# Gate and x0 projections as plain fp32 matmuls inside the spectral stage of a hybrid attention and Hyena layer

**Profile.** One profiled execution on the slowest core, in us unless ns is written; L12 is line 12 of the kernel. 1 busy time (PEld: TensorE's weight loads), 2 busy tenths in 40 slices (PEclk: granted clock), 3 DMA queues, 4 the chain that ended last, 5 costly groups with the idle time before them and its releaser, 6 DMA issues. The chain is left out here.

```text
span 1148.6 us, 13293 instructions; the slowest of 8 cores (1134.8 to 1148.6 us)
## 1 busy us (share of the span) xinstructions
PE 905.2 (79%) x5170; PEld 725.4 (63%) x5170; DVE 770.3 (67%) x910; ACT 420.2 (37%) x616; POOL 495.0 (43%) x236
## 2 busy tenths in 40 slices
PE   5668469999987765357989979389876769999895
PEld 1123137888863322137989979348765769999895
DVE  5769779895654999948256795647767258888102
ACT  0378543211112211005212344415543447666332
POOL 0136611010000777721311458613254729888583
PEclk9897859999997888667989999769988979999898
DMA  6975633110003100017456885102243416666461
GB/s 177 310 255 157 195 128 110 37 37 19 1 1 128 43 23 0 0 29 237 122 157 209 278 254 160 47 21 73 89 151 92 143 63 178 185 182 185 129 183 54
DMA packets 51367, 139.06 MB, mean 121 GB/s; under 512 B 6173, under 2 KB 10789, under 8 KB 49191
## 3 DMA queue, kind: packets, MB, share of 16 engines
q1 hardware_dynamic: 38375, 113.96, 32.7%
q10 hardware_dynamic: 12930, 24.27, 7.1%
HBM read 129.67 MB, written 5.77 MB: 118 GB/s over the span
## 5 line engine op out<-in xcount | busy, mean ns | idle before, releaser
L1027 POOL TENSOR_TENSOR ring_w_lo<-ring_w_raw,ring_w_hi 128x1024 fp32r<-128x1024 f32 x80 | 194.2, 2436 | 78.0 <-ACT ring_w_hi L1022 77.7
L1027 POOL TENSOR_TENSOR loc_w_lo<-loc_w_raw,loc_w_hi 128x1024 fp32r<-128x1024 f32 x32 | 80.4, 2521 | 129.0 <-ACT loc_w_hi L1022 128.8
L1022 ACT ACTIVATE ring_w_hi<-ring_w_raw 128x1024 fp32r<-128x1024 f32 x80 | 84.4, 1057 | 76.3 <-DMA ring_w_raw<-in_w_down 36.3
L134 PE MATMUL hyin_acc<-hyin_act_hi,hyin_w_hi 128*128 128x512 f32 x256 | 100.8, 394 | 10.3 <-DVE hyin_act_lo L695 10.3
L134 PE MATMUL up_acc<-ffn_hi,ring_w_hi 128*128 128x258 f32 x352 | 100.8, 286 | 7.1 <-DVE ffn_lo L2015 5.6
L135 PE MATMUL hyin_acc<-hyin_act_lo,hyin_w_hi 128*128 128x512 f32 x256 | 100.3, 392 | 0.0
L136 PE MATMUL hyin_acc<-hyin_act_hi,hyin_w_lo 128*128 128x512 f32 x256 | 100.2, 392 | 0.0
L136 PE MATMUL up_acc<-ffn_hi,ring_w_lo 128*128 128x258 f32 x352 | 99.3, 282 | 0.0
L135 PE MATMUL up_acc<-ffn_lo,ring_w_hi 128*128 128x258 f32 x352 | 99.2, 282 | 0.0
L134 PE MATMUL loc_acc<-loc_win_hi,loc_w_hi 128*128 128x260 f32 (+1 forms) x256 | 80.2, 313 | 15.7 <-POOL loc_w_lo L1027 9.8
L1337 DVE SCALAR_TENSOR_TENSOR loc_wm_and_sum<-loc_wm_and_sum,cond 128x512 f32<-128x512 f32 x56 | 62.7, 1119 | 39.5 <-DMA loc_wm_and_sum<-in_w_mod 35.7
(11 more groups left out here) (362 smaller groups left out, 2663.4 us busy)
## 6 DMA issues: line engine op xcount, KB each, us to landing
ring_w_raw<-in_w_up SPq DMA_DIRECT2D x44, 512.0 KB, 3.8
loc_w_raw<-in_w_in SPq DMA_DIRECT2D x32, 512.0 KB, 5.2
loc_wm_and_sum<-in_w_mod ACTq DMA_DIRECT2D x64, 256.0 KB, 4.4
ring_w_raw<-in_w_down SPq DMA_DIRECT2D x22, 512.0 KB, 3.7
filt_wm<-in_w_mod SPq DMA_DIRECT2D x8, 1024.0 KB, 19.5
filt_xs<-in_x SPq DMA_DIRECT2D x8, 1024.0 KB, 14.3
ring_w_raw<-in_w_merge SPq DMA_DIRECT2D x14, 512.0 KB, 3.7
u<-in_x SPq DMA_DIRECT2D x6, 1024.0 KB, 5.3
```

Source lines behind the costliest of these rows:

```text
L134: nc.tensor.matmul(out, w_hi, x_hi, start=first, stop=False)
L1022: self.nc.scalar.activation(self.hi[:, slot, :, :], self.raw[:, slot, :, :] if there is None else there, ACT.Copy).then_inc(self.hi_done, 1)
L1027: self.nc.gpsimd.tensor_tensor(self.lo[:, slot, :, :], self.raw[:, slot, :, :] if there is None else there, self.hi[:, slot, :, :].bitcast ...
```

**Old kernel.**

| | us |
|---|---|
| time, median of three | 1150.95 |
| profiled execution, span of the slowest core | 1148.6 |
| PE / DVE / ACT / POOL busy | 905.2 / 770.3 / 420.2 / 495.0 |
| spectral stage: first transform's matmuls start / last start | 352.7 / 468.1 |
| local stage: first product starts / last product starts | 525.6 / 725.5 |
| first and last copy of a q chunk start | 640.4 / 652.8 |
| DVE waits for pieces of modulation weights (L1337) | 35.7 |

**Task.**

```python
h = modulate(rmsnorm(x, norm_mix_pre), sh_mix, sc_mix)
q, k, v, hy, gl = split_proj(h @ w_in + b_in)        # 1024 -> 3*512 + 3*512 + 2*1024
y_na = neighbourhood_attention(axial_rope(q), axial_rope(k), v, q, k_c, v_c, rpb)
x0, x1, v = jnp.split(dwconv(hy, conv_w, conv_b), 3, axis=-1)
y_hy = x0 * long_conv(x1 * v, k_circ, skip)          # by FFT over the whole sequence
g_na, g_hy = jnp.split(jax.nn.sigmoid(gl), 2, axis=-1)
x = x + g_mix * rmsnorm((g_na * (y_na @ w_o_na) + g_hy * (y_hy @ w_o_hy)) @ w_out, norm_mix_post)
# then a gated ConvFFN of the same pattern: up, convolution, down
```

**Change tried.** The x0 and gate projections (4 and 16 chunks) leave the local stage. The spectral stage loads the core's own 260 tokens and 20 chunks of weights, modulates the tokens in fp32 and multiplies with plain fp32 matmuls: one chunk between the even and the odd matmuls of transforms 1 to 16, four behind the last. The sums of the transforms have two pairs of banks instead of three. In the local stage the 64 pieces are spread over the 26 jobs left, the x0 convolution runs ahead of them, and the q partners are fetched behind the last job. Some tensors are placed elsewhere in SBUF.

```diff
 def hyena_phase(nc, core):
-    PAIRS = 3
+    PAIRS = 2
+    NQ = REACH
+    WQ, QB = 2, 2
+    columns = [("x0", n) for n in range(KH)] + [("gate", n) for n in range(2 * KD)]
...
+        def columns_after(n):
+            return range(n, len(columns)) if n == len(work) - 1 else range(0)
+        def columns_between(n):
+            return range(max(n - 1, 0), n)
...   # sync
-            for i in range(3, HALVES):
-                sp.wait_ge(spec_mm, 2 * made["half", i - 3])
-                sp.dma_start(kc[:, i % 3, :, :], ...)
+            for j in range(WQ):
+                load_columns(j)
+            for n, (kind, i) in enumerate(work):
+                if kind == "half" and i + 3 < HALVES:
+                    sp.wait_ge(spec_mm, 2 * (n + 1))
+                    sp.dma_start(kc[:, i % 3, :, :], d["kc"][i + 3]...)
+                for j in (*columns_between(n), *columns_after(n)):
+                    if j + WQ < len(columns):
+                        load_columns(j + WQ)
...   # tensor, in spectrum(n, src), between r = 0 and r = 1
+                    if r:
+                        for j in columns_between(n):
+                            if j == QB - 1:
+                                pe.wait_ge(own_scaled, KD)
+                            project(j)
...
+            def project(j):
+                pe.wait_ge(w_own_in[j % WQ], 16 * (j // WQ) + 16)
+                if j >= QB:
+                    pe.wait_ge(own_out, j - QB + 1)
+                for k in range(KD):
+                    if j == 0:
+                        pe.wait_ge(own_done, k + 1)
+                    last = nc.tensor.matmul(own[:, j % QB, 0:NQ], w_own[:, j % WQ, k, :], x_own[:, k, :], start=(k == 0), stop=(k == KD - 1))
+                last.then_inc(own_mm, 1)
+            pe.wait_ge(pick_in, 16)
+            nc.tensor.matmul(own[:, QB - 1, 0:near], pick[:, 0, :], core.rs[:, ds(REACH_AT, near)], start=True, stop=True)
+            nc.tensor.matmul(own[:, QB - 1, near:NQ], pick[:, 1, :], core.rs[:, 0:NQ - near], start=True, stop=True).then_inc(spread, 1)
...   # scalar
+            act.dma_start(pick[:, :, :], d["pick"][:, 0:2, :]).then_inc(pick_in, 16)
+            act.dma_start(x_own[:, :, :], d["xw"][:, :, ds(REACH_AT, NQ)]...).then_inc(own_in, 16)
...   # behind the copy of the even sums of transform n
+                if n == 0:
+                    act.wait_ge(cols, 3)
+                    for k in range(KD):
+                        act.wait_ge(own_scaled, k + 1)
+                        nc.scalar.activation(x_own[:, k, :], x_own[:, k, :], ACT.Identity, bias=col[:, 1, k:k + 1]).then_inc(own_done, 1)
+                for j in (*columns_between(n), *columns_after(n)):
+                    own_columns(j)      # x0_proj: Identity with bias; gates: Sigmoid with bias
...   # vector, ahead of spectrum(0, ...)
+            dve.wait_ge(own_in, 16)
+            dve.wait_ge(spread, 1)
+            dve.wait_ge(cols, 3)
+            for k in range(KD):
+                nc.vector.scalar_tensor_tensor(x_own[:, k, :], x_own[:, k, :], col[:, 0, k:k + 1], own[:, QB - 1, 0:NQ], ALU.mult, ALU.mult
+                                               ).then_inc(own_scaled, 1)
...
 def local_phase(nc, core):
-        jobs = ([("k", ...)] + [("v", ...)] + [("q", ...)] + [("x0", n) for n in range(KH)] + [("gate", n) for n in range(2 * KD)])
+        jobs = ([("k", ...)] + [("v", ...)] + [("q", ...)])
-        pieces = {j: range(2 * j - 2, min(2 * j, PIECES)) for j in range(1, PIECES // 2 + 1)}
-        sums_at = {KD // 2 * (g + 2): g for g in range(GROUPS)}
+        at_job = [PIECES * max(j - 1, 0) // (len(jobs) - 2) for j in range(len(jobs))]
+        pieces = {j: range(at_job[j - 1], at_job[j]) for j in range(1, len(jobs))}
...   # scalar
-                if j == first_of["x0"]:
-                    act.wait_ge(evac, j)
-                    act.wait_ge(rotated, KH)
-                    partners(q_partner, q, qp_in)
...   # scalar, behind all jobs
+            act.wait_ge(evac, len(jobs))
+            act.wait_ge(rotated, KH)
+            partners(q_partner, q, qp_in)
...   # vector
+            for n in range(KH):
+                x0_conv(n)
             for j, (kind, n) in enumerate(jobs):
                 if 2 <= j < 2 + KH:
                     rotate(j - 2)
-                if kind == "x0":
-                    x0_conv(n)
                 for m in pieces.get(j, ()):
                     weigh(m)
```

More of the change, by code:

```diff
@@ L791, in hyena_phase @@
         u_own = core.u_own
+        x_own, w_own = sb("x_own", [P, KD, NQ]), sb("w_own", [P, WQ, KD, P])
+        pick, col = sb("pick", [P, 2, P]), sb("col", [P, 3, KD])
+        own = ps("own", [P, QB, BANK])
         flip = ps("flip", [P, 2, D_HYENA])
@@ L800, in hyena_phase @@
             sem(n) for n in ("firsts", "firsts_out", "corr_step", "inv_mm", "scaled", "y_done"))
+        pick_in, own_in, cols, spread, own_scaled, own_done, own_mm, own_out = (
+            sem(n) for n in ("pick_in", "own_in", "cols", "spread", "own_scaled", "own_done", "own_mm", "own_out"))
+        w_own_in = [sem(f"w_own_in{b}") for b in range(WQ)]
         block_ctx = ExitStack()
@@ L826, in _, with load_columns @@
                 sp.dma_start(ends[j:j + 1, 1, :], d["kc"][BLOCKS + 1 - j, 0, 0:1, :] if j else d["kc_next"]).then_inc(ends_in, 16)
-            for i in range(3, HALVES):
-                sp.wait_ge(spec_mm, 2 * made["half", i - 3])
-                sp.dma_start(kc[:, i % 3, :, :], d["kc"][i].rearrange("s p c -> p s c")).then_inc(kc_in[i % 3], 16)
+            def load_columns(j):
+                kind, m = columns[j]
+                if j >= WQ:
+                    sp.wait_ge(own_mm, j - WQ + 1)
+                sp.dma_start(w_own[:, j % WQ, :, :], d["w_in"][(X00 if kind == "x0" else GATE0) + m]).then_inc(w_own_in[j % WQ], 16)
+            for j in range(WQ):
[3 more added lines that the diff above has]
+                    sp.wait_ge(spec_mm, 2 * (n + 1))
+                    sp.dma_start(kc[:, i % 3, :, :], d["kc"][i + 3].rearrange("s p c -> p s c")).then_inc(kc_in[i % 3], 16)
+                for j in (*columns_between(n), *columns_after(n)):
+                    if j + WQ < len(columns):
+                        load_columns(j + WQ)
         @block.tensor
@@ L850, in _ @@
             last.then_inc(firsts, 1)
+            pe.wait_ge(pick_in, 16)
+            near = HALF_WIN - REACH_AT
+            nc.tensor.matmul(own[:, QB - 1, 0:near], pick[:, 0, :], core.rs[:, ds(REACH_AT, near)], start=True, stop=True)
+            nc.tensor.matmul(own[:, QB - 1, near:NQ], pick[:, 1, :], core.rs[:, 0:NQ - near], start=True, stop=True).then_inc(spread, 1)
             pe.wait_ge(dft_in, 16)
@@ L870, in _ @@
                     spectrum(n, ut[:, step % 2, :, :])
+                for j in columns_after(n):
+                    project(j)
             pe.wait_ge(const_in, 32)
@@ L886, in _, with own_columns @@
         def _(act):
+            def own_columns(j):
+                kind, m = columns[j]
+                act.wait_ge(own_mm, j + 1)
+                if kind == "x0":
+                    nc.scalar.activation(core.x0_proj[:, m, :], own[:, j % QB, 0:NQ], ACT.Identity,
+                                         bias=vec[:, VEC["b_in"] + X00 + m:VEC["b_in"] + X00 + m + 1]).then_inc(own_out, 1)
+                else:
+                    nc.scalar.activation(core.gates[:, m, :], own[:, j % QB, 1:LOCAL + 1], ACT.Sigmoid,
+                                         bias=vec[:, VEC["b_in"] + GATE0 + m:VEC["b_in"] + GATE0 + m + 1]).then_inc(own_out, 1)
+            act.dma_start(pick[:, :, :], d["pick"][:, 0:2, :]).then_inc(pick_in, 16)
+            act.dma_start(x_own[:, :, :], d["xw"][:, :, ds(REACH_AT, NQ)].rearrange("k p t -> p k t")).then_inc(own_in, 16)
             act.wait_ge(firsts, 1)
@@ L913, in spectrum @@
                 tt(dst[:, 1:FT:2, :], even[:, n % 2, :, :], odd, ALU.subtract).then_inc(spec_done, 1)
+            nc.vector.tensor_scalar(col[:, 2, :], core.mod[:, SC_MIX:SC_MIX + KD, 0], 1.0, None, ALU.add).then_inc(cols, 1)
+            nc.vector.tensor_copy(col[:, 1, :], core.mod[:, SH_MIX:SH_MIX + KD, 0]).then_inc(cols, 1)
+            dve.wait_ge(cols, 2)
+            nc.vector.tensor_tensor(col[:, 0, :], col[:, 2, :], vec[:, VEC["mix_pre"]:VEC["mix_pre"] + KD], ALU.mult).then_inc(cols, 1)
+            dve.wait_ge(own_in, 16)
[4 more added lines that the diff above has]
+                                               ).then_inc(own_scaled, 1)
             spectrum(0, spec_d[:, 0, :, :])
@@ L1051, in local_phase @@
         wm, mod_sum = wm_and_sum[:, 0:WM, :], wm_and_sum[:, WM:, :]
-        x0_proj = sb("x0_proj", [P, 2, NQ])
+        x0 = sb("x0", [P, KH, LOCAL])
         q_rot = core.raw["q_rot"]
@@ L1062, in local_phase @@
         k, v = kv[:, 0:KH * WIN].rearrange("p (c t) -> p c t", t=WIN), kv[:, KH * WIN:].rearrange("p (t c) -> p t c", c=D_ATTN)
-        kx, q, gates = core.raw["kx"], core.raw["q"], core.gates
```

(51 more changed lines are left out.)

**Effect.** The kernel now needs 0.68% more time.

The changed kernel takes 1162.06 us, the kernel before beside it 1152.53 us (medians of 20 runs each). In some runs a die's cores are granted a lower clock and take longer; the ratio, the 1160.0 us of the changed kernel's other 13 runs and all times further down leave such runs or cores out. The ratio is 1.0068, with a 95% interval from 1.0044 to 1.0092: slower by about 8 us. 1128 us were forecast.

The account below looks back on a forecast made before the run. VectorE was taken to set the spectral stage's pace, and the arrival and weighing of the 64 modulation pieces the local stage's. From 1151 us, 37 won locally and 14 added spectrally gave 1128 us, range 1108 to 1148.

Parts of the forecast that it names:

- The stage ends near 690 instead of 727: 37 us won.: Local stage: twenty chunks removed, 64 modulation pieces at 1.4 to 1.8 us each end at 675, then the q partners; 37 us won.
- The spectral stage, forecast 14 us longer: Spectral stage: waits and lower clock cost perhaps 8 us, loading and scaling own tokens about 6 us; 14 us in all.
- The strongest way to slower: Spectral stage: TensorE stays at half clock, eight steps add 116 us, kernel about 1230 us; slower overall had chance 0.08.
- The exposed tail: Local stage's end: q partners, once hidden, stand open; about 6 us of DMA and three passes, less than 3.4 us each.
- The four last chunks of the new products: Behind the spectral transforms: 14 us of products fit where TensorE did nothing from 470 to 490 us.

**Why the prediction was wrong.**

The main cause: the change also moved the sums over the modulation weights. TensorE forms the sum of a group of eight weighed pieces by eight small products; they stood four jobs (chunks of the local stage) behind the load of the group's last pieces, and now stand one job behind. TensorE stood eight times in front of them, 49.4 us a core where the kernel before had 3.2. The changed kernel took 1160.0 us (the median of the 13 runs that the ratio uses). With its sums three jobs behind and nothing else changed, it took 1122.2 and 1127.3 us, where the kernel before took 1152.8. With the sums one job behind in the kernel before and nothing else changed, that kernel went from 1152.4 to 1200.8 us (the slowest of four cores).

Point by point:

- **The step that failed: "The stage ends near 690 instead of 727: 37 us won."** It let the 64 pieces of modulation weights run at 1.4 to 1.8 us each, their way through four buffers, and had no term for TensorE's wait for their sums. They ran at 2.2 us: 140.5 us from the first to the last, where the forecast had 105. A piece is issued only when a job ends, a job could not end while TensorE waited for the sum, and the sum needed pieces issued one job of 2.9 us before, which are weighed only after 3.5 us of DMA and their turn on VectorE. The local stage with its tail (first local product to the first main product of attention) shrank by 6.7 us (229.5 to 222.8). With the sums three jobs behind it shrank by 41.8 us (to 187.7), and the pieces took 104.0 us, 1.6 us each. So the 37 us were sound for the pieces' own pace; the new place of the sums was overlooked in the diff.
- **The spectral stage, forecast 14 us longer, was 11.1 us longer.** The forecast named 6 us for loading and scaling the core's own tokens and 8 us for waits between the engines and stretches at the lower clock. The first part is larger: VectorE waited 16.0 us for the own tokens' DMA and scaled them for 3.3 us (core 0), and its first combination of a transform began 26.1 us behind the last Hyena input product instead of 17.7, medians over eight cores. The second is smaller: from VectorE's first combination to its last it took 125.9 us instead of 121.7. With one eighth of the new products the stage lost only 3 us of 195.3 (four cores). TensorE fits a chunk of 3.7 us into every transform beside VectorE's pace, as forecast.
- **The strongest way to slower, half clock through the spectral stage, did not come.** The granted clock there was 0.95 to 1.00 from 370 to 510 us (core 0). Slower it became by another way that the prediction did not have.
- **The exposed tail was real, but one of its terms was not.** From the last local product to the first main product of attention it is 44.1 us instead of 30.8. The last pieces, weighed until 7.4 us behind the last local product, their sum and three passes over q stand there in the open. The forecast had 6 us of DMA for the q partners (copies of q with its blocks of 32 rows exchanged, for the rotation) there too; VectorE waited for them on no core. The passes took 1.24 us each, not the 3.4 us they took before, beside GpSimd's splits of weights. In the kernel before with the sums one job behind, where GpSimd stood idle at that time (core 1), they took 1.24 us as well.
- **The four last chunks of the new products, behind the transforms,** filled a gap, as forecast: TensorE's wait ahead of the inverse transform fell from 28.1 to 6.5 us (core 0).
- **Attention grew by 3.1 us**, from its first main product to the first merge product. That was not foreseen. Every kernel with the change has it, wherever its sums stand (89.0 to 90.0 us on cores 0 to 3, against 87.4 in the kernel before and 86.1 in that kernel with its sums one job behind), so it does not come from the sums; no run isolates what it comes from.

The Trainium skill, "TensorE: Matmul & The Clock Gate", section "Step-by-step: what each phase is for", says that matmuls stay in program order and that only weight loads are pulled ahead. The trace agrees: in the changed kernel products whose weights had long been split stood behind the eight small ones for 50.3 us. "DMA: Bandwidth & Descriptors", section "Rules for kernel authors", of the Trainium skill advises to issue a DMA early and to wait on its semaphore late. Three jobs instead of one between the load of a group's last pieces and the wait for their sum is that rule, with VectorE's weighing in between, and here it is worth about 35 us: 1160.0 us against 1124.7, the mean of the two runs with three jobs.

"Perfetto Trace Analysis", section "Optimization Strategy", of the Trainium skill reads a gap that repeats on the engine that should be full as a possible want of buffers. Here it was not that: the buffers for pieces and sums stayed as they were, four and two, and most of the gap went (49.4 to 16.4 us) when the wait alone was moved.

**What to carry to other kernels.**

When a loop is cut shorter, look at every piece of work that was hung into it by job number: the distance between the issue of a load and the wait for its result is counted in jobs, but it must cover a time. A wait on the engine whose progress triggers the next loads closes a ring, and its cost then shows on several engines at once with none of them full, as here with TensorE at 11.9 to 17.2 of 20 us. Price a change by that ring as well as by each engine's own load, and read the whole diff, also where it only seems to renumber.

**What the runs showed of the hardware.**

Eight fp32 products of 128x128 by 260 columns took 3.67 us at a granted clock of 1.00. The 24 fp32r products that stood for them in the local stage of the kernel before, 0.12 us apart, took 3.10 us. Plain fp32 thus cost TensorE about a fifth more here. It spares ScalarE and GpSimd the split of the weights: ScalarE's busy time went from 420.2 to 402.2 us, GpSimd's from 495.0 to 444.2 (the slowest cores).

Filling the idle time of TensorE in the spectral stage raised its granted clock: from 390 to 450 us it was 0.80 to 0.91 in the kernel before, 1.00 on all cores in the changed one, and 0.80 to 0.84 on four cores when seven eighths of the new products were left out. What the higher clock gave back was not measured apart. In the local stage of the changed kernel, with eight waits of 2.8 to 12.0 us, the granted clock was 0.74 to 0.91 (core 0, 610 to 710 us). Behind the wait of 12.0 us the products ran at first at the lower of the clock's two levels, 0.21 us apart, and then at the full one, 0.12 us apart.

GpSimd's work slowed VectorE's: a pass over 128x1040 elements took 3.4 us on VectorE while GpSimd split weights, and 1.24 us while GpSimd stood idle, in the same kernel but for the place of the sums.
